# Even projection in another order of columns, with mixer A and most of B's token shift between its blocks, and a shorter RWKV preparation

**Profile.** The page is one execution under the profiler, slowest core; times in us unless marked ns, Lnnn a source line. Parts: engine busy times, 40 slices in busy tenths (PEclk is TensorE's granted clock), DMA queues, the critical chain, the costliest instruction groups (busy, mean ns, idle before and its releaser), DMA issues.

```text
span 2628.0 us, 42440 instructions
## 1 busy us (share of the span) xinstructions
PE 2182.0 (83%) x17560; PEld 1948.6 (74%) x17560; DVE 1139.4 (43%) x1436; ACT 555.4 (21%) x799; POOL 195.8 (7%) x316
## 2 busy tenths in 40 slices
PE   7976399489989999999995284666799899999996
PEld 6974299389759999999994132444487599999995
DVE  3225743631143444422323679996231434444222
ACT  2120222021033222211212131211130322222111
POOL 0000021100000000000002611002300000000000
PEclk9985699799999999999997576787899999999998
DMA  3220000026242222222221302111425322222220
GB/s 132 80 91 2 0 3 4 19 73 233 96 160 73 81 80 80 89 80 80 79 81 51 107 26 68 51 52 55 129 89 196 132 73 72 80 86 84 78 85 39
DMA packets 73218, 208.22 MB, mean 79 GB/s; under 512 B 11328, under 2 KB 34016, under 8 KB 67328
## 3 DMA queue, kind: packets, MB, share of 16 engines
q1 hardware_dynamic: 56208, 143.50, 17.4%
q0 software_dynamic: 13552, 60.76, 6.3%
q10 hardware_dynamic: 3328, 2.10, 0.3%
HBM read 197.65 MB, written 8.67 MB: 79 GB/s over the span
## 4 chain that ended last, share of the span: by engine, by line
PE 73%; DVE 16%; issue 5%; ACT 2%; POOL 2%; POOLq 1%; DMA 1%; DVEq 0%; ACTq 0%; SPq 0%
PE ps L380 39%; PE ps L1592 11%; PE ps L783 5%; PE ps L328 5%; DVE SC L1969 3%; DVE SC L1966 3%; PE ps L530 2%; PE ps L1371 1%; PE ps L1353 1%; PE ps L1297 1%; PE ps L1295 1%; POOLq L2031 1%; DVE SC L1875 1%; DVE SC L1871 1%; PE ps L1844 1%
## 5 line engine op out<-in xcount | busy, mean ns | idle before, releaser
L380 PE MATMUL ps<-split 128*128 128x288 f32 x7632 | 1034.0, 298 | 69.3 <-DVE split L451 39.7
L380 PEld LDWEIGHTS ps<-split 128*128 128x128 f32 x7632 | 1030.6, 191 | 71.8 <-issue 60.1
L401 DVE TENSOR_TENSOR split<-ring,split 128x1024 fp32r<-128x1024 f32 (+1 forms) x191 | 246.7, 1292 | 651.3 <-ACT split L395 651.2
L395 ACT ACTIVATE split<-ring 128x1024 fp32r<-128x1024 f32 (+1 forms) x191 | 211.8, 1112 | 786.7 <-PE ps L380 515.7
L1592 PE MATMUL ps<-hidden_high,split 128*128 128x288 f32 x1408 | 249.3, 300 | 10.8 <-DVE split L401 10.8
L1592 PEld LDWEIGHTS ps<-hidden_high,split 128*128 128x128 f32 x1408 | 210.3, 192 | 11.3 <-issue 11.3
L1592 PE MATMUL ps<-hidden_low,split 128*128 128x288 f32 x704 | 153.2, 299 | 0.0
L328 PE MATMUL ps<-H,ring 128*128 128x288 f32 x512 | 124.9, 406 | 1.0 <-ACT H L339 1.0
L328 PEld LDWEIGHTS ps<-H,ring 128*128 128x128 f32 x512 | 97.1, 190 | 27.9 <-issue 1.2
L1592 PEld LDWEIGHTS ps<-hidden_low,split 128*128 128x128 f32 x704 | 114.9, 192 | 0.0
L1912 PE MATMUL ps<-PJ,SC 64*128 64x128 f32 (+3 forms) x64 | 20.6, 737 | 71.0 <-DVE SC L1979 43.7
(11 more groups left out here) (418 smaller groups left out, 2431.3 us busy)
## 6 DMA issues: line engine op xcount, KB each, us to landing
ring<-in_w_gu SPq DMA_DIRECT2D x88, 512.0 KB, 3.6
ring<-in_w_d SPq DMA_DIRECT2D x32, 704.0 KB, 4.1
PJ<-in_mk POOLq DMA_DIRECT2D x12, 1024.0 KB, 8.8
ring<-in_w_ein SPq DMA_DIRECT2D x22, 512.0 KB, 3.6
ring<-in_w_oin SPq DMA_DIRECT2D x17, 512.0 KB, 3.6
ring<-in_w_xk SPq DMA_DIRECT2D x16, 512.0 KB, 4.2
SC<-in_mv POOLq DMA_DIRECT2D x8, 1024.0 KB, 12.7
ring<-in_w_xv SPq DMA_DIRECT2D x16, 512.0 KB, 3.9
```

The lines of the kernel that those rows point to most:

```text
L380: mm = nc.tensor.matmul(ps[:, 2 * (o % 2) + h, 0:HT], lhsT[:, c % 2, w], rhs[:, kt, h * HT:(h + 1) * HT], start=(kt == 0 and n == 0), stop ...
L395: nc.scalar.activation(g.w_parts[0][:, c % 2, :], ring[:, b % SLOTS, 0:g.kt * P], ACT.Copy).then_inc(S("w_high"), 1)
L401: nc.vector.tensor_tensor(wl[:, c % 2, :], ring[:, (g.g0 + c) % SLOTS, 0:g.kt * P], wh[:, c % 2, :], ALU.subtract)\
```

**Timings so far.**

| | us |
|---|---|
| median of 3 runs (lowest to highest) | 2634.45 (2632.68 to 2635.73) |
| the profiled execution's own time | 2629.63 |
| its span, first to last instruction | 2628.0 |
| TensorE busy, share of the span | 2182.0, 83% |
| VectorE busy | 1139.4, 43% |
| ScalarE busy | 555.4, 21% |
| POOL busy | 195.8, 7% |

**Computes.**

```python
p = rmsnorm(x) @ e_w_in                     # 1024 columns for A, 1792 for B
# A: chunked gMLP
z = gelu(pa); u, v = z[..., :512], z[..., 512:]
v = layer_norm(v); s = tril(ws) applied to chunks of 128 rows of v, + bs
out_a = u * s                               # v of the samples is an output too
# B: RWKV-7
prev = one token back (for the first token the stored shift)
pm = pb + (prev - pb) * mu
r, w_lo, k, v, a_lo, g_lo = split(pm)
w = -softplus(-(w0 + tanh(w_lo) @ wB)) - 0.5;  decay = exp(-exp(w))
a = sigmoid(a0 + a_lo @ aB);  g = sigmoid(g_lo) @ gB
kk = k * k_k, each head of 64 divided by sqrt(sum of its squares + 1e-12)
k = k * (1 + (a - 1) * k_a)
y, state = scan over tokens (r, decay, k, v, kk, a);  out_b = groupnorm(y) + ..., times g
```

**Change tried.** The 22 blocks of the projection come in another order (`EIN_TILES`; the weights are laid out so on the host): v of A, u of A, then B's tiles. The loops of this projection are written out, and `split_product` gets an `after(c)`, called behind block c. Mixer A's steps stand in these `after` functions on three engines, in place of `a_pe`, `a_act`, `a_dve`. The bias of the mixing is one matmul of 512 columns per group. The token shift is no longer a difference and a mix: ScalarE writes (1 - mu) x the tile (`share_act`), VectorE adds mu x the tile one token back (`shift_dve`); nine of the 14 tiles get it between the blocks, five after them. Weights for A load after the first take, into space beside the norm's; LoRA weights, a 0/1 matrix of heads, `reset`, the states and the page table still load after the last take, and `b_in` counts ten transfers, 160. TensorE now waits for them ahead of its first LoRA product. In B's preparation w and a are computed per tile k in the two 64-row halves of the array; the norm of k is summed to 8 rows (one per head), root and reciprocal are taken of 8 x 576, and a product spreads it back; k's new value is made from a on ScalarE (four activations) and one product on POOL; constants move into the exponentials' scale; the gate's product comes last, is copied by ScalarE, and TensorE waits for that copy (`b_gate`) ahead of the scan. The scan's first products wait for the operands one by one (`b_ready` 1, 2, 3).

The diff, cut to its core (indented less; of functions replaced as a whole the old text stands above):

```diff
+EIN_TILES = [4, 5, 6, 7, 0, 1, 2, 3, 20, 21, 8, 9, 10, 11, 18, 19, 16, 17, 12, 13, 14, 15]
+EARLY = list(range(8, 16)) + [18]
+REST = (9, 8, 5, 6, 7)
...
+    if g is G_EIN:
+        for c in range(g.n):
+            body(0, c)
...
-A_SQ = PM[:, 0:4, :]
+A_SQ = H[:, 4:8, :]
...
+A_VT = Ht[:, 4 * T:4 * T + 2048].rearrange("p (c n) -> p c n", c=4)
+A_VS = PMt[0:TS, 5 * T:5 * T + 512]
+WS = PMt[:, 6 * T:6 * T + 512].rearrange("p (g t) -> p g t", g=4)
+WSS = PMt[0:TS, 6 * T + 512:6 * T + 768].rearrange("p (g t) -> p g t", g=4)
+BS = PMt[0:1, 6 * T + 768:6 * T + 1280]
+BSS = PMt[0:1, 6 * T + 1280:6 * T + 1536]
+SH0 = carry[:, 0:14 * NS].rearrange("p (k b) -> p k b", k=14)
+OMU, OKA = carry[:, 112:126], carry[:, 126:130]
...
+def ein_act(act):
+    def after(it, c):
+        if c == 4:
+            act.wait_ge(S("out_taken"), 4)
+            nc.scalar.activation(A_V, A_V, ACT.Gelu_apprx_tanh).then_inc(S("a_acted"), 1)
+        if c == 8:
+            act.wait_ge(S("out_taken"), 8)
+            nc.scalar.activation(A_U, A_U, ACT.Gelu_apprx_tanh).then_inc(S("a_acted"), 1)
+        if c == 9:
+            act.wait_ge(S("a_products"), 2)
+            nc.scalar.activation(two(A_MU), pair(6), ACT.Sqrt, bias=eps[:, 0:1], scale=1.0 / AW).then_inc(S("a_acted"), 1)
+        if c - 1 in EARLY:
+            act.wait_ge(S("out_taken"), c)
+            share_act(EIN_TILES[c - 1] - 8)
+        if c == 13:
+            act.wait_ge(S("b_mixed"), 6)
+            nc.scalar.activation(WA[0:64, :], WA[0:64, :], ACT.Tanh).then_inc(S("b_sig"), 1)
+            nc.scalar.activation(GL, GL, ACT.Sigmoid).then_inc(S("b_sig"), 1)
+        if c == 15:
+            act.wait_ge(S("a_products"), 3)
+            nc.scalar.activation(A_VT, ps[:, 4:8, :], ACT.Copy).then_inc(S("a_rows"), 1)
+    scaled_high(act, G_EIN, 0, None, None, after)
...
+def ein_pe(pe):
+    def after(c):
+        if c == 5:
+            pe.wait_ge(S("a_acted"), 1)
+            column_sums(pe, A_V, 4, ones[:, :]).then_inc(S("a_products"), 1)
+        if c == 8:
+            pe.wait_ge(S("a_squares"), 1)
+            column_sums(pe, A_SQ, 6, ones[:, :]).then_inc(S("a_products"), 1)
+        if c == 14:
+            pe.wait_ge(S("cst_in"), 16)
+            pe.wait_ge(S("a_normed"), 1)
+            for n in range(NCH):
+                for g in range(4):
+                    mm = nc.tensor.transpose(ps[:, 4 + n, g * P:(g + 1) * P], A_V[:, g, n * CH:(n + 1) * CH], C("ident"))
+            mm.then_inc(S("a_products"), 1)
...
+        if c == 18:
+            pe.wait_ge(S("a_rows"), 2)
+            for g in range(4):
+                o = ps[:, 4 + g, :].rearrange("p (c t) -> p c t", c=NCH)
+                nc.tensor.matmul(o, ones[0:1, :], bc(BS[:, g * CH:(g + 1) * CH], NCH), start=True, stop=True,
+                                 skip_group_check=True)
+                for n in range(NCH):
+                    mm = nc.tensor.matmul(o[:, n, :], A_VT[:, n, g * P:(g + 1) * P], WS[:, g, :], start=False, stop=True,
+                                          skip_group_check=True)
+            mm.then_inc(S("a_products"), 1)
+        if c == 20:
+            pe.wait_ge(S("a_out"), 1)
+            for g in range(4):
+                o = ps[:, 4, g * TS:(g + 1) * TS]
+                nc.tensor.matmul(o, A_VS[:, g * P:(g + 1) * P], WSS[:, g, :], start=True, stop=False)
+                mm = nc.tensor.matmul(o, ones[0:1, :], BSS[:, g * TS:(g + 1) * TS], start=False, stop=True)
+            mm.then_inc(S("a_products"), 1)
+    split_product(pe, G_EIN, norm=0, after=after)
+def ein_dve(dve, link):
...
+    def after(it, c):
...
+        if c == 6:
+            dve.wait_ge(S("a_products"), 1)
+            link(nc.vector.tensor_scalar(two(A_MU), pair(4), 1.0 / AW, None, ALU.mult))
+            dve.wait_ge(S("a_acted"), 1)
+            link(nc.vector.tensor_tensor(A_V, A_V, bc(A_MU, 4), ALU.subtract))
+        if c == 7:
+            nc.vector.tensor_tensor(A_SQ, A_V, A_V, ALU.mult).then_inc(S("a_squares"), 1)
+        if c == 9:
+            dve.wait_ge(S("cst_in"), 16)
+            dve.wait_ge(S("b_in"), 80)
+            link(nc.vector.tensor_tensor(WS, WS, bc(C("upper"), 4), ALU.mult))
+            link(nc.vector.tensor_tensor(WSS, WSS, bc(C("upper")[0:TS, 0:TS], 4), ALU.mult))
+        if c == 10:
+            dve.wait_ge(S("a_acted"), 3)
+            link(nc.vector.reciprocal(A_MU, A_MU))
+        if c == 11:
+            link(nc.vector.tensor_tensor(A_V, A_V, bc(A_MU, 4), ALU.mult))
+        if c == 12:
+            for k in range(4):
+                ins = nc.vector.tensor_scalar(A_V[:, k, :], A_V[:, k, :], G("ln_g", k), G("ln_b", k), ALU.mult, ALU.add)
+                if k < 3:
+                    link(ins)
+            ins.then_inc(S("a_normed"), 1)
+        if c - 2 in EARLY:
+            shift_dve(dve, EIN_TILES[c - 2] - 8, EARLY.index(c - 2))
+        if c == 17:
+            dve.wait_ge(S("a_products"), 4)
+            nc.vector.tensor_copy(A_VS, ps[0:TS, 4, :]).then_inc(S("a_rows"), 1)
+        if c == 19:
+            dve.wait_ge(S("a_products"), 5)
+            dve.wait_ge(S("a_acted"), 2)
+            nc.vector.tensor_tensor(H[:, 0:4, 0:TP], A_U[:, :, 0:TP], ps[:, 4:8, :], ALU.mult).then_inc(S("a_out"), 1)
+        if c == 21:
+            dve.wait_ge(S("a_products"), 6)
+            nc.vector.tensor_tensor(H[:, 0:4, TP:T], A_U[:, :, TP:T],
+                                    ps[:, 4, 0:4 * TS].rearrange("p (g t) -> p g t", g=4), ALU.mult).then_inc(S("a_out"), 1)
+    split_take(dve, G_EIN, step=take_one, after=after, first=lambda: rinv_dve(dve, 0, link))
...
+LORA = SC[:, 0:1024]
+HEAD_OF = SC[:, 1024:1056].rearrange("p (k h) -> p k h", k=4)
...
+def share_act(k):
+    nc.scalar.activation(PM[:, k, :], PB[:, k, :], ACT.Copy, scale=OMU[:, k:k + 1]).then_inc(S("b_scaled"), 1)
+def shift_dve(dve, k, n):
+    dve.wait_ge(S("b_scaled"), n + 1)
+    d, s = PM[:, k, :], PB[:, k, :]
+    dq, sq = (v[:, TP:T].rearrange("p (b t) -> p b t", b=NS) for v in (d, s))
+    for o, i in ((d[:, 1:TP], s[:, 0:TP - 1]), (dq[:, :, 1:LS], sq[:, :, 0:LS - 1]), (dq[:, :, 0], SH0[:, k, :])):
+        nc.vector.scalar_tensor_tensor(o, i, G("mu", k), o, ALU.mult, ALU.add).then_inc(S("b_mixed"), 1)
+    for n, k in enumerate(REST):
+        shift_dve(dve, k, len(EARLY) + n)
+    dve.wait_ge(S("b_mixed"), 42)
     dve.wait_ge(S("stored"), STORED["cv"])
     for k in range(4):
         nc.vector.tensor_scalar(KI[:, k, :], K[:, k, :], G("k_k", k), None, ALU.mult).then_inc(S("b_kk"), 1)
     dve.wait_ge(S("b_kk"), 4)
     nc.vector.tensor_tensor(RD, KI, KI, ALU.mult).then_inc(S("b_kk"), 1)
+    dve.wait_ge(S("b_in"), 160)
+    for k in range(4):
+        dve.wait_ge(S("b_sig"), 2 * k + 3)
+        nc.vector.tensor_tensor_scan(LC[:, k, :], RESET, KD[:, k, :], 0.0, ALU.mult, ALU.add).then_inc(S("b_scan"), 1)
     dve.wait_ge(S("b_scan"), 4)
     nc.vector.tensor_tensor(KD, LC, KD, ALU.subtract).then_inc(S("b_before"), 1)
     dve.wait_ge(S("b_root"), 1)
+    for h in range(2):
+        c = slice(h * HT, (h + 1) * HT)
+        nc.vector.reciprocal(KNR[:, c], KN[:, c]).then_inc(S("b_kk"), 1)
+    dve.wait_ge(S("b_products"), 6)
+    link(nc.vector.tensor_tensor(flat(KI), all_banks, flat(KI), ALU.mult))
+    dve.wait_ge(S("b_sig"), 10)
+    dve.wait_ge(S("b_sig"), 14)
+    link(nc.vector.tensor_tensor(BI, BI, KI, ALU.mult))
     dve.wait_ge(S("b_decay"), 1)
+    nc.vector.tensor_tensor(KD, KD, KI, ALU.mult).then_inc(S("b_before"), 1)
     dve.wait_ge(S("b_decay"), 2)
+    nc.vector.tensor_tensor(BI, BI, RD, ALU.mult).then_inc(S("b_ready"), 1)
+    dve.wait_ge(S("consts_set"), 6)
+    dve.wait_ge(S("b_before"), 2)
+    nc.vector.tensor_tensor(KI, K, RD, ALU.mult).then_inc(S("b_ready"), 1)
+    dve.wait_ge(S("b_ready"), 2)
     dve.wait_ge(S("b_decay"), 3)
     nc.vector.tensor_tensor(RD, R, LC, ALU.mult).then_inc(S("b_ready"), 1)
+    dve.wait_ge(S("b_ready"), 3)
...
 def b_pre_act(act):
+    act.wait_ge(S("a_out"), 2)
+    for k in REST:
+        share_act(k)
+    act.wait_ge(S("b_shift"), 2)
+    act.wait_ge(S("b_mixed"), 42)
     for k in range(4):
+        act.wait_ge(S("b_products"), k + 1)
+        nc.scalar.activation(two(KD[:, k, :]), pair(4 * (k % 2)), ACT.Sigmoid, bias=G("w0", k)).then_inc(S("b_sig"), 1)
+        nc.scalar.activation(two(BI[:, k, :]), pair(4 * (k % 2) + 2), ACT.Sigmoid, bias=G("a0", k)).then_inc(S("b_sig"), 1)
+    act.wait_ge(S("b_sig"), 10)
     for k in range(4):
+        nc.scalar.activation(AK[:, k, :], BI[:, k, :], ACT.Identity, bias=OKA[:, k:k + 1], scale=G("k_a", k)).then_inc(S("b_sig"), 1)
+    act.wait_ge(S("b_products"), 5)
+    nc.scalar.activation(two(KN), ps[0:HB, 0:2, 0:HT], ACT.Sqrt, bias=eps[0:HB, 2:3]).then_inc(S("b_root"), 1)
     act.wait_ge(S("b_before"), 1)
+    nc.scalar.activation(KD, KD, ACT.Exp, scale=-DECAY).then_inc(S("b_decay"), 1)
+    nc.scalar.activation(RD, LC, ACT.Exp, scale=DECAY).then_inc(S("b_decay"), 1)
     act.wait_ge(S("b_decay"), 2)
```

(58 more changed lines are left out.)

175 lines of the change are left out of this document (35 added, 140 removed).

**Effect.** The kernel now needs 3.2% less time.

The changed kernel took a median of **2549.05 us** (2544.29 to 2559.46, 4 runs) beside 2635.09 us (2632.68 to 2636.59, 4 runs) for the kernel before, a ratio of 0.968 [0.9646, 0.9713], 86.0 us less. The forecast was 2547.7 us, with a range of 2537 to 2565. The profiled execution took 2552.68 us, 3.6 above the median of its four; before it was 2629.63.

What follows compares the result with a forecast made beforehand. The projection was taken as TensorE-bound, followed by a 157.0 us serial stretch. A's products 19.9 plus tail 50.4 make 70.3, saving 86.7 from 2629.63; plus 4.8 for the median gives 2547.7 us, range 2537 to 2565.

Steps and rivals of the forecast that it cites:

- Serial stretch into the blocks: Mixer A's VectorE and ScalarE work goes under TensorE's projection blocks at zero cost; only A's TensorE work stays on the path.
- Rival (b): Projection blocks: VectorE or ScalarE becomes late inside them, 28 us of inserted work exposed, 2576 us; chance 0.07.
- rival (e): Between projection blocks: waits are mutual, TensorE idles through A's chain, A's gain of 50.7 us is gone, 2598; chance 0.01.
- A's products at full clock: Mixer A's TensorE work between blocks: sums 7.8, transposes 2.2, mixing 3.6, bias 3.4, sample part 2.9; 19.9 us, bounds 19.9 to 25.0.
- the price of the mixing: A's mixing at full clock: 32 products at 0.112, 3.6 us, and bias as 8 instructions of 0.43, 3.4 us.
- rival (d): Projection blocks 6 to 21: one-row products let the clock fall to 0.50, 102.4 us plus 20 more, 2670; chance 0.02.
- The tail: B's preparation, from the last projection block's end to the scan's start: 50.4 us.
- The load wait: Start of B's preparation: TensorE's first LoRA product waits for all ten loads, until 10.2 us after the last block.
- rival (a): B's preparation: LoRA pairs in the two array halves don't overlap, +7.3 us and some clock, 2558 us; chance 0.12.
- rival (c): B's preparation: POOL's product holds VectorE's reciprocals until 31.7 in place of 25.6, +6 us, 2554; chance 0.05.
- Held by the gate and not by its operands: Scan start, 50.4 us after the last block: set by the gate's product and copy, with VectorE through at 49.
- The rest, unchanged: The scan itself and all behind it move unchanged, with no change in length.

Runs made afterwards that it cites:

- the dose: Changed kernel with each one-row bias product of A's mixing issued three times: 2562.84 us; the same with all 128 rows: 2549.06 us.

**Why the prediction was right, and where two errors cancelled.**

**Serial stretch into the blocks: right.** A's work on VectorE and ScalarE, and nine shifts of B, hide completely; TensorE never waits between the blocks, and seven shifts taken out made no block shorter. Rival (b), 2576, and rival (e), 2598, fall.

**A's products at full clock, 19.9: mis-sized, 29.3.** The sums (7.76) and transposes (2.19) cost what the earlier trace rows said, and the sample part 2.9 as halved. The step that failed is the price of the mixing, 3.6 + 3.4 = 7.0, taken from products on all 128 rows. Even at full clock the one-row form takes 8.56 (four times 1.05 + 1.09): a one-row product of 512 columns in two instructions takes 1.05 us, not 0.86, and eight products 1.09, not 0.90. The rest is the clock: 13.0 us for the four groups, 4.4 more, and 1.9 and 1.5 us in the blocks behind. That is rival (d)'s mechanism, which I took from the earlier trace rows and gave 0.02 because I thought of it as spreading over 16 blocks. It did not spread: the blocks themselves brought the clock back, 4 us after they began, so its price in this trace was 4.4 + 1.9 + 1.5 = 7.8 us, and not 102 for the blocks and 20 for A's products. In the five other traces with this code it was 1.6, 1.6 and three times nothing. A mechanism seen in a row should have been priced at its small size too, as a term and not as a rival. With 128 rows the four groups take exactly 7.0. The sample part, which alternates between 64 rows and one, took 0.36 us per pair of instructions at full clock, half of the 0.72 of the earlier trace rows. The Trainium skill (TensorEngine Tiling (Array Packing), Tiling Modes) says that a change of mode drains the array. With a drain of fixed length the sum would have been 22.8; the trace shows none of fixed length, as 0.36 is half of 0.72.

**The tail, 50.4: 48.1, right by terms that mostly held.** The load wait was 9.35 (forecast 10.2). The LoRA pairs overlap: 24 instructions in 5.08 us, all 32 done 15.8 us behind the block instead of 19.0, so rival (a), 2558, falls. The sums to heads took 4.05 (5.8 forecast), the reciprocals 1.95 and 1.8 as forecast. POOL did not hold them: its product took 5.31 us, not 7.9, from 219.77 on, and the first reciprocal started in the midst of it, at once behind the root, so rival (c), 2554, falls. The 7.9 was scaled from a product that was itself held up: the 1.76 us of the earlier trace rows is the longest of 22 on that line, whose median is 1.27 us. The Trainium skill (SBUF — State Buffer, SBUF: two separate sides) gives the lock to a VectorE operation in a two-port mode, or with two SBUF inputs beside a POOL operation that reads SBUF. The reciprocals have one input, and the trace agrees that they don't need the lock. One thing was missed: with the sums early it is ScalarE that sets the root, through k's four activations (3.14, to 20.4 us behind the block) and an exposed table load of 1.28. So the root ends at 22.5 (25.6 forecast). The spread took 8.0 us at clock 0.50 in place of 5.8 and gave 2.2 of that back; the gate's product, 5.5 in place of 6.8, gave the rest of the 2.3.

**"Held by the gate and not by its operands": half right.** It was the last to end, but with it out of the way the tail was only 1.3 to 3.5 us shorter: the experiment that moved it found VectorE's last products right behind.

**The rest, unchanged: right within 2.2 us.** The 2096.1 to 2108.7 us of the shared code behind the start of the output projection show that 2.2 is within what executions differ by. The way from the scan's first mask to that start differs too, 194.9 to 201.2 us by trace, with the granted clock late in the scan.

So +9.4, +0.4 and +2.2 against -2.3 make the profiled execution 9.8 us longer than forecast; it also lies 3.6 above its median, where the forecast took it to lie 4.8 below. Those 8.4 us against the 9.8 are why the medians are only 1.4 apart, and that is luck: nothing in the prediction says on which side of its median a profiled execution falls. The range as a whole held, but the bound of A's products, 19.9 to 25.0, did not hold 29.3.

**What stays open.** With one row and otherwise unchanged blocks the clock fell within A's products in three of six traces, with 128 rows in none of five. In these traces the falls cost 7.8, 1.6 and 1.6 us, so they may be part of the 10 us between the two groups of run times; no run shows how much. The trace of 2547.7 us, in the lower group, has a fall too. The dip in the last block (8.0 in place of 6.6) came in three of three traces with the bias on 128 rows and the sample part alternating, in two of seven with one row (the dose among them), and in neither of two with one alternation: rows in use alone don't explain it, and it wasn't followed further.

**What to carry to other kernels.**

Between dense matmuls, a product that uses one row of the array can cost more than its own time, because the clock can fall while TensorE is fully busy: put a bias on all 128 rows, with zeros below, and issue it once ahead of its products. What that is worth differs by execution, here 1.6 us for the slower instructions, and for the clock 0 to 7.8 with the sample part. Serial work of VectorE and ScalarE goes under a TensorE-bound stretch for nothing as long as each step's slack per block is counted. When the last wait of a stretch is removed, look how far behind it the next engine ends, since here the scan's first product came 4.2 to 6.4 us sooner and its first mask 1.3 to 3.5.
